# Differential attention scores: two 64-row matmuls per bank in place of two 128-row matmuls with zeroed halves

**Profiler page.** One profiled execution on the slowest core, in us unless ns is written; L12 is line 12 of the kernel. 1 busy time (PEld: TensorE's weight loads), 2 busy tenths in 40 slices (PEclk: granted clock), 3 DMA queues, 4 the chain that ended last, 5 costly groups with the idle time before them and its releaser, 6 DMA issues.

```text
span 1088.5 us, 18451 instructions; the slowest of 8 cores (1084.5 to 1088.5 us)
## 1 busy us (share of the span) xinstructions
PE 1036.1 (95%) x7470; PEld 988.9 (91%) x7470; DVE 701.0 (64%) x977; ACT 503.0 (46%) x843; POOL 218.6 (20%) x203
## 2 busy tenths in 40 slices
PE   5999999999999999998899999999999999868996
PEld 5999999999999999998577899999999999748973
DVE  5544542244444545657655899977698877767995
ACT  5422331232232223213544666665566665647993
POOL 0000000000001330000011354442344442101980
PEclk9999999999999999999999999999999999988999
DMA  9533433233243213213001977885577875599994
GB/s 251 153 97 91 121 100 78 62 95 97 86 126 100 78 59 97 79 30 97 20 22 57 279 242 216 253 270 173 167 232 222 261 262 164 163 300 267 281 294 146
DMA packets 66291, 168.36 MB, mean 155 GB/s; under 512 B 5152, under 2 KB 31776, under 8 KB 66080
## 3 DMA queue, kind: packets, MB, share of 16 engines
q1 hardware_dynamic: 66208, 167.20, 51.2%
HBM read 166.92 MB, written 0.26 MB: 154 GB/s over the span
## 4 chain that ended last, share of the span: by engine, by line
PE 81%; DVE 9%; issue 5%; DMA 2%; ACT 1%; POOL 1%; SPq 0%; POOLq 0%; DVEq 0%; ACTq 0%
PE tile L558 41%; PE tile L566 21%; PE tile L568 10%; DVE w_lo L1278 5%; PE aux L771 1%; PE tile L930 1%; DMA h<-x_t 1%; DMA raw<-w_gu 1%; PE aux L576 1%; PE tile L739 1%; PE aux L586 1%; PE aux L759 1%; ACT w_hi L996 1%; DVE neg_max L1525 0%; PE aux L690 0%
## 5 line engine op out<-in xcount | busy, mean ns | idle before, releaser
L996 ACT ACTIVATE w_hi<-raw 128x1024 fp32r<-128x1024 f32 (+2 forms) x173 | 183.3, 1062 | 357.1 <-PE tile L558 324.2
L558 PE MATMUL tile<-xg,w_hi 128*128 128x264 f32 x1760 | 289.6, 287 | 11.6 <-DVE xg L1288 10.8
L558 PEld LDWEIGHTS tile<-xg,w_hi 128*128 128x128 f32 x1760 | 245.8, 191 | 12.2 <-issue 11.5
L1278 DVE TENSOR_TENSOR w_lo<-raw,w_hi 128x1024 fp32r<-128x1024 f32 (+2 forms) x173 | 220.2, 1274 | 50.7 <-ACT w_hi L996 47.6
L566 PE MATMUL tile<-xg_near,w_hi 128*128 128x416 f32 x720 | 217.1, 367 | 2.6 <-DVE xg_near L1288 2.6
L568 PE MATMUL tile<-xg_near,w_lo 128*128 128x208 f32 x720 | 186.3, 259 | 0.0
L558 PE MATMUL tile<-xg,w_lo 128*128 128x264 f32 x880 | 178.4, 285 | 0.0
L1278 DVE TENSOR_TENSOR w_lo<-raw_more,w_hi 128x1024 fp32r<-128x1024 f32 (+1 forms) x90 | 125.5, 1400 | 21.6 <-ACT w_hi L996 19.3
L566 PEld LDWEIGHTS tile<-xg_near,w_hi 128*128 128x128 f32 x720 | 135.0, 188 | 3.7 <-DVE xg_near L1288 3.1
L568 PEld LDWEIGHTS tile<-xg_near,w_lo 128*128 128x128 f32 x720 | 137.6, 191 | 0.0
L558 PEld LDWEIGHTS tile<-xg,w_lo 128*128 128x128 f32 x880 | 136.7, 190 | 0.0
(11 more groups left out here) (261 smaller groups left out, 1457.6 us busy)
## 6 DMA issues: line engine op xcount, KB each, us to landing
raw<-w_gu SPq DMA_DIRECT2D x92, 512.0 KB, 4.3
raw_more<-w_gu SPq DMA_DIRECT2D x62, 512.0 KB, 4.8
raw<-w_dn SPq DMA_DIRECT2D x31, 704.0 KB, 5.1
raw_more<-w_dn SPq DMA_DIRECT2D x17, 704.0 KB, 5.9
raw<-w_ab SPq DMA_DIRECT2D x17, 512.0 KB, 3.8
raw<-w_abo SPq DMA_DIRECT2D x8, 512.0 KB, 4.2
w_tails<-w_gu SPq DMA_DIRECT2D x7, 512.0 KB, 7.9
raw_late<-w_gu SPq DMA_DIRECT2D x6, 512.0 KB, 11.3
```

Source lines behind the costliest of these rows:

```text
L558: mm = pe.matmul(pair[:, bank, 0:HALF_T], wt, x[:, part, bank * HALF_T:(bank + 1) * HALF_T], start=start and n == 0, stop=stop and n == 2)
L996: act.activation(hi, raw, ACT.Copy).then_inc(hi_ready, 1)
L1278: dve.tensor_tensor(lo, raw, hi, ALU.subtract).then_inc(lo_ready, 1)
```

**Starting point.**

- median of 3 runs: 1091.24 us (1088.03 to 1091.37)
- profiled execution, span of the slowest core: 1088.5 us (cores 1084.5 to 1088.5)
- granted TensorE clock, mean by core: 0.984 to 0.989; 1.00 from 515 to 580 us
- busy: TensorE, VectorE, ScalarE, GpSimd: 95%, 64%, 46%, 20%
- L739, differential scores: 64 matmul records, 18.4 us busy, 518.6 to 547.4 us
- L744, masks of all items: 48 records, 13.2 us busy
- TensorE busy in 450 to 515, 523 to 527, 551 to 570 us: 61.85 of 65, 3.34 of 4, 18.11 of 19 us
- VectorE busy in the same stretches: 40.38, 3.11, 10.87 us

**Computes.**

```python
def diff_attention(q, k, v, lam, k_valid):        # q, k: heads 4, maps 2, features 64
    scale = DIFF_HEAD_DIM ** -0.5
    def block(args):
        qb, qi = args
        s = jnp.einsum('bqhcd,bkhcd->bhcqk', qb, k).astype(jnp.float32) * scale
        m = causal_mask(qi, idx, k_valid)
        p = jax.nn.softmax(jnp.where(m, s, NEG_INF), axis=-1)
        w = p[:, :, 0] - lam * p[:, :, 1]
        return jnp.einsum('bhqk,bkhe->bqhe', w.astype(v.dtype), v)
```

**Change tried.** The query goes to one tile whose two halves both hold features, with no zeros beside them. For each bank two fp32 matmuls follow, one on partitions 0 to 63 and one on 64 to 127, into the two pairs of banks. Both sets' waits stand ahead of the first matmul, and the four masks behind the last; the semaphore of set one goes after its second mask. The other attention's items keep their order.

```diff
--- before.py
+++ after.py
@@ -328,7 +328,7 @@
         low = dict(ckv=place("low_ckv", [P, 2, 2, T], F32R, c), cq=place("low_cq", [P, 2, 2, NEAR], F32R, c))
         assert at_act + HEADS * 2 * NEAR * 4 <= c[0]
         dk = [place(f"dk{i}", [P, T], F32, c) for i in range(DH)]
-        dq = [[place(f"dq{i}_{j}", [P, NEAR], F32, c) for j in range(2)] for i in range(DH)]
+        dq = [place(f"dq{i}", [P, NEAR], F32, c) for i in range(DH)]
         kr = [place("kr", [P, T], F32, c)]
         dv = place("dv", [P, 5, DH * P], F32, c)
         assert c[0] <= end_act, (c[0], end_act)
@@ -724,22 +724,39 @@
 
                     pe.wait_ge(masks_in, 32)
                     pe.wait_ge(placed, proj.placed)
-                for c, (x, pair, before) in enumerate(it["sets"]):
+                def set_free(pair, before):
+
                     if before is not None:
 
                         pe.wait_ge(exp_done, before + 1)
                     else:
 
                         pe.wait_ge(tile_out, [t for t in proj.tiles if t.pair == pair][-1].o + 1)
+
+                if it["kind"] == "diff":
+                    hd = it["hd"]
+                    for x, pair, before in it["sets"]:
+                        set_free(pair, before)
+                    for bank in range(2):
+                        for c, (x, pair, before) in enumerate(it["sets"]):
+                            part = slice(64 * c, 64 * (c + 1))
+                            pe.matmul(tiles_ps[pair][0:nq, bank, 0:HALF_T], dq[hd][part, q0:q0 + nq],
+                                      dk[hd][part, bank * HALF_T:(bank + 1) * HALF_T], start=True, stop=True)
+                    for x, pair, before in it["sets"]:
+                        for bank in range(2):
+                            m0 = P + it["qb"] * T + bank * HALF_T
+                            mm = pe.matmul(tiles_ps[pair][0:nq, bank, 0:HALF_T], ident_bf[:, 0:nq],
+                                           m_ab[:, m0:m0 + HALF_T], start=False, stop=True, skip_group_check=True)
+                        mm.then_inc(scores_full, 1)
+                    return
+                for x, pair, before in it["sets"]:
+                    set_free(pair, before)
                     for bank in range(2):
                         cols = tiles_ps[pair][0:nq, bank, 0:HALF_T]
                         ks = slice(bank * HALF_T, (bank + 1) * HALF_T)
                         hd = it["hd"]
-                        if it["kind"] == "diff":
-                            pe.matmul(cols, dq[hd][c][:, q0:q0 + nq], dk[hd][:, ks], start=True, stop=True)
-                        else:
-                            pe.matmul(cols, mqn[hd][:, q0:q0 + nq], mkn[hd][:, ks], start=True, stop=False)
-                            pe.matmul(cols, mqr[hd][:, q0:q0 + nq], kr[0][:, ks], start=False, stop=True)
+                        pe.matmul(cols, mqn[hd][:, q0:q0 + nq], mkn[hd][:, ks], start=True, stop=False)
+                        pe.matmul(cols, mqr[hd][:, q0:q0 + nq], kr[0][:, ks], start=False, stop=True)
                         m0 = P + it["qb"] * T + bank * HALF_T
                         mm = pe.matmul(cols, ident_bf[:, 0:nq], m_ab[:, m0:m0 + HALF_T], start=False, stop=True,
                                        skip_group_check=True)
@@ -1454,13 +1471,13 @@
                 else:
                     dve.tensor_tensor(as_wide(pre), wide(aux_ps[a % 2]), as_wide(sin), ALU.mult).then_inc(aux_out, 1)
                 dve.wait_ge(aux_out, a + 1)
-                if t.dst in ("dk", "kr"):
-                    dst = (dk if t.dst == "dk" else kr)[t.index]
+                if t.dst in ("dk", "kr", "dq"):
+                    dst = {"dk": dk, "kr": kr, "dq": dq}[t.dst][t.index]
                     dve.tensor_tensor(dst[:, :], pre[:, 0:n], turned[:, 0:n], ALU.add).then_inc(placed, 1)
                 else:
 
-                    dve.wait_ge(zeroed, {"dq": 0, "mqr": DH, "sk": DH + 2}[t.dst] + t.index + 1)
-                    a_half, b_half = {"dq": lambda: dq[t.index], "mqr": lambda: mqr[2 * t.index:2 * t.index + 2],
+                    dve.wait_ge(zeroed, {"mqr": 0, "sk": 2}[t.dst] + t.index + 1)
+                    a_half, b_half = {"mqr": lambda: mqr[2 * t.index:2 * t.index + 2],
                                       "sk": lambda: sk}[t.dst]()
                     dve.tensor_tensor(a_half[0:64, :], pre[0:64, 0:n], turned[0:64, 0:n], ALU.add)
                     dve.tensor_tensor(b_half[64:P, :], pre[64:P, 0:n], turned[64:P, 0:n], ALU.add).then_inc(placed, 1)
@@ -1830,8 +1847,6 @@
                     sum_squares(st.norm * KD, st.near, read)
                 elif st.kind == "proj":
 
-                    pool.wait_ge(used, st.tiles[0].units[0])
-                    zeros_beside(dq)
                     for t in st.tiles:
                         for j in t.jobs:
                             if j["what"] == "low_stats":
```

**Forecast.** The prediction took a ring through VectorE and ScalarE to bound the first differential items, TensorE from item four. With overlap (2.7 us) at three in four against some 8.5 us without, 1091.2 + 3.3 = 1094.5 us, range 1089 to 1101.

**Outcome.** The kernel now needs 0.78% more time.

The changed kernel takes 1098.34 us (median of 4 runs, 1097.53 to 1102.21) against 1091.3 us for the kernel before. The ratio of the two is 1.0078, 95% interval [1.0056, 1.01]: slower by 8.5 us, and by 6.1 to 10.9 us with the interval.

The account below looks back on a forecast made before the run.

Parts of the forecast that it names:

- the ring: In the differential items of attention, a circle of waits through VectorE and ScalarE sets the period: 3.52 us before, 4.3 predicted.
- TensorE comes into the ring: In the differential items, waiting for both maps and putting masks last adds TensorE's scores to the circle of waits.
- Eight passes of 0.22 us in about five places, 1.1 us: In a differential item's scores, matmuls of different row halves overlap, so eight passes take 1.1 us.
- The lost step ahead: In differential items, TensorE's lead is lost: 0.75 us for each of items two to four, 0.5 for item one.
- shorter scores and later start about cancel: From differential item four on, where TensorE limits, both effects about cancel: -0.7 to +0.5 us an item.
- The sum of 3.3 us: Over the whole kernel, time added to 1091.2 us, with overlap weighted at three in four, giving 1094.5 us.
- three in four: Weight given to the row halves' matmuls overlapping in the differential scores, the case that costs 2.7 us.
- one in four: Weight left for no overlap of the row halves' matmuls in the differential scores, the case of some 8.5 us.
- If nothing overlaps, some 8.5 us: Case at one in four: differential score matmuls do not overlap, the ring is 1.4 us longer, the whole some 8.5 us.
- Zero fills and the second placing: In the projections, zero fills and the second of two placing operations were off the path, so nothing was counted.

**Why the prediction had the direction right and left out one of two terms.**

The forecast was 1094.5 us, with 1089 to 1101, so 3.3 us more than before. Measured were 1098.34 us, by the ratio 8.5 us more than before.

**The main cause.** Two costs of about the same size, both in the stretch of the differential items, the first of the attention stage. First, TensorE now waits for both exponentials of the item before, and so enters the ring of VectorE and ScalarE, the circle of waits that sets the pace of these items. Second, in this ring TensorE's granted clock falls from 1.00 to 0.50, that is from 2.4 to 1.2 GHz, and eight passes take 2.07 us for 1.09. With the clock held at 1.00 by added matmuls the changed kernel was 4.4 us slower than before (ratio 1.004 [1.0026, 1.0054]) instead of 8.5 (1.0078 [1.0056, 1.01]). In the traces the stretch of the differential items is 30.2 us before, an estimated 34.1 to 34.4 us after at full clock (measured 35.0 with the added matmuls, which delay two steps by 0.9 us together and shorten others by some 0.1 each), and 37.7 to 41.2 us after as it is, by core.

**"TensorE comes into the ring."** Right. Moving only the second map's wait ahead of the first matmul, in the kernel before, gave a stretch of 34.7 us for 30.2, at clock 1.00 on seven cores of eight, and a time 3.6 us longer (ratio 1.0033 [1.002, 1.0046]).

**"Eight passes of 0.22 us in about five places, 1.1 us."** Right in the sum: 1.09 us at full clock, against 1.8 us in sequence. The passes start two at a time, four times 0.22 us or a little more, and the rest goes to the step from the last pass to the first mask. With the clock held in both, packed passes made the stretch 35.0 us and 128-row passes in the same order 40.7: the overlap is worth 5.7 us. It is real, and it is spent. The new order with the masks last costs some 5 to 6 us without overlap (40.7 us, of which up to 0.9 may be the added matmuls, against 34.7 us for the late wait alone), and the overlap about makes up for that. What stays is the late start.

The Trainium skill, page "TensorE: Matmul & The Clock Gate", section "The mechanism", says that matmuls on different row groups run at the same time. The trace agrees (1.09 for 1.8 us).

**The lost step ahead, 2.7 us for items one to four.** Mis-sized, by a little: they lost 3.3 us at full clock, item one alone 0.9 where 0.5 was counted, and the whole stretch 3.9 to 4.2 us. Of the later items the forecast said that shorter scores and later start about cancel, -0.7 to +0.5 us each. Item six came 1.1 us later behind item five, with no values between them, and the gains of 0.2 and 0.5 us in the steps from items four and six, which have values, did not cover it. The range for an item held only where the ten matmuls of values follow its scores, which is every second item.

**The sum of 3.3 us.** It does not come out of its parts: 2.7 us at three in four and 8.5 us at one in four make 4.15 us, so 1095.4 and not 1094.5 us. The gap is small beside what was left out.

**The step that failed: a sum at one clock.** Every pass was priced at 0.22 us since the clock before was 1.00 throughout the stretch. The forecast itself lengthened the ring and shortened TensorE's work in it, and it did not ask what the clock would do. That term, put at nothing, measured 3.3 to 7.1 us by core (37.7 to 41.2 less 34.1 to 34.4), beside 3.9 to 4.2 us for the ring.

**A number met by another cause.** "If nothing overlaps, some 8.5 us" is just what was measured, but its condition did not occur: the halves overlap. That the time lies inside the stated range is luck in this sense, since the range reached so far up for a lack of overlap and not for the clock. The case itself was priced fairly: 128-row matmuls in the new order with the clock held took 9.5 us more than the kernel before (ratio 1.0087 [1.007, 1.0104]). Whoever sees only the time would take it for proof that the row halves ran one after the other; the 1.09 us that the first item's eight passes took rules it out.

**What brought the clock down.** Two situations suffice each for itself. The new order with 128-row matmuls only, where TensorE waits in the ring, lost the clock on all cores (ratio 1.0128), on two of them only at the seventh of the eight items. So did 64-row matmuls alone in the old order, where TensorE was recorded as busy for 20.00 of 20 us at clock 0.50 (ratio 1.026). The late wait alone, with 128-row matmuls, kept it on seven cores of eight, though TensorE waits in the ring there too, 1.3 us in a step of 4.36 (0.36 and 0.97). The changed kernel has both the new order and the 64-row matmuls, and no run separates their shares. On its slowest core the fall came between 517 and 518 us, within the first item and before the ring's first long wait of 2.03 us; on three other cores the first item ran wholly at full clock and the fall came later. What the clock answers to stays open beyond this.

**Zero fills and the second placing, counted at nothing.** Nothing contradicts it: the differential scores begin at 516.6 to 519.2 us before and at 516.4 to 518.5 us after, by core. It was not tested alone.

**What to carry to other kernels.**

Before packing two small matmuls into one array, look at what each of them waits for: if the packing joins waits that were staggered, the later one is paid wherever TensorE was ahead, here 4.4 us in a stretch of 30.2. Price the result at both clock levels when the change makes TensorE's work shorter while something else sets the pace. And test the clock as a cause by filling the idle time with harmless matmuls: here that gave back about half of the loss (8.5 to 4.4 us), though no useful work was changed. It also moves other steps a little, so compare its steps with those of the plain kernel where the clock was full.

**What the runs showed of the hardware.**

- Where 64-row fp32 matmuls of both row halves follow each other, two passes start within 0.04 us of each other and the next two 0.22 us later, the step of a single 128-row pass. Eight of them took 1.09 us until a 128-row mask could start, against 1.8 us for eight 128-row passes.
- 64-row fp32 passes on one row half, taken in twos between 128-row masks, are dearer than 128-row passes: 0.64 us for two and 0.21 us for the mask at full clock, against 0.45 and 0.11. Whether this is the price of changing between 64 and 128 rows, as the 0.3 us from the last 64-row pass to the mask in the packed order suggests, was not tested alone.
- A weight load does hide behind the pass ahead on the same rows: the passes of the kernel before step by 0.22 us, with loads of 0.15 to 0.19 us between them, while a mask of the same 264 columns takes 0.11 us, so that load and pass one after the other would not fit. The Trainium skill, page "TensorE: Matmul & The Clock Gate", section "The mechanism", lets a load run ahead of running matmuls where the row group does not conflict or where it goes to the background weight buffer, and in its list says that a load overlaps with a running matmul only when the row group differs. The trace agrees with the first of these and not with the second, and the measurement decides.
- TensorE can be recorded as busy all of the time and still be granted half the clock: 20.00 of 20 us at 0.50, from 560 to 580 us of the kernel with 64-row matmuls in the old order.
- The fall comes at another moment on each core, so that the same instructions took 37.7 to 41.2 us in one execution; with the clock at 1.00 all cores agreed within 0.01 us (34.97 to 34.98).
